# A key and value layer in split rounded products, with its convolution summed in PSUM and late modulation rows spread over four stages

**Profile.** How to read it: one execution, slowest core, us unless ns; L and a number is a source line. 1 busy time by engine, 2 the same in 40 slices (tenths; PEclk the granted TensorE clock), 3 DMA queues, 4 the chain that set the end, 5 groups by cost and what they waited for, 6 DMA issues and landing times. The chain is left out here.

```text
span 4380.8 us, 70242 instructions
## 1 busy us (share of the span) xinstructions
PE 4246.8 (97%) x26191; PEld 3613.4 (82%) x26191; DVE 2891.2 (66%) x4957; ACT 1866.3 (43%) x2812; POOL 216.7 (5%) x532
## 2 busy tenths in 40 slices
PE   8999999999998999999999999999999999999999
PEld 1984444968998889888888888788888899999999
DVE  5549875777687665558876665555555567765746
ACT  1520000454763334444455555444444464454534
POOL 0000000000004630000000000000000100200000
PEclk9999999999999999999999999999999899999999
DMA  9457653437876335456655555666666444444454
GB/s 367 159 201 269 239 214 150 141 126 276 287 239 201 102 107 177 157 201 210 208 192 182 183 183 190 217 215 215 215 215 215 151 175 174 145 156 153 172 194 155
DMA packets 211398, 846.34 MB, mean 193 GB/s; under 512 B 67536, under 2 KB 105696, under 8 KB 122096
## 3 DMA queue, kind: packets, MB, share of 16 engines
q1 hardware_dynamic: 211184, 843.37, 55.2%
HBM read 792.85 MB, written 50.45 MB: 192 GB/s over the span
## 5 line engine op out<-in xcount | busy, mean ns | idle before, releaser
L2569 PE MATMUL bank<-rounded,rounded 128*128 128x512 f32 x2048 | 738.2, 403 | 7.6 <-DVE rounded L2715 7.6
L2571 PE MATMUL bank<-rounded,rounded 128*128 128x256 f32 x2048 | 574.3, 280 | 0.0
L3393 PE MATMUL bank<-rounded,rounded 128*128 128x256 f32 x1856 | 533.6, 288 | 9.2 <-DVE rounded L3639 6.0
L3394 PE MATMUL bank<-rounded,rounded 128*128 128x256 f32 x1856 | 526.0, 283 | 0.0
L3395 PE MATMUL bank<-rounded,rounded 128*128 128x256 f32 x1856 | 526.0, 283 | 0.0
L290 DVE TENSOR_TENSOR rounded<-arena,rounded 128x1024 fp32r<-128x1024 f32 x255 | 312.4, 1225 | 306.0 <-ACT rounded L283 306.0
L2569 PEld LDWEIGHTS bank<-rounded,rounded 128*128 128x128 f32 x2048 | 386.9, 189 | 95.3 <-issue 8.1
L3639 DVE TENSOR_TENSOR rounded<-arena,rounded 128x1024 fp32r<-128x1024 f32 x230 | 289.5, 1259 | 241.3 <-ACT rounded L3440 240.6
L205 PE MATMUL bank<-arena 128*128 128x512 f32 x1024 | 443.4, 595 | 2.3 <-PEq L101 2.3
L283 ACT ACTIVATE rounded<-arena 128x1024 fp32r<-128x1024 f32 x255 | 270.6, 1062 | 394.2 <-PE bank L2955 389.2
L2623 ACT ACTIVATE rounded<-arena 128x1024 fp32r<-128x1024 f32 x256 | 271.6, 1061 | 372.0 <-PE bank L2571 370.5
(11 more groups left out here) (499 smaller groups left out, 9164.7 us busy)
## 6 DMA issues: line engine op xcount, KB each, us to landing
arena<-in_w_in SPq DMA_DIRECT2D x244, 1024.0 KB, 4.8
arena<-in_peer_u SPq DMA_DIRECT2D x128, 1024.0 KB, 4.9
arena<-in_peer_v SPq DMA_DIRECT2D x128, 1024.0 KB, 4.8
arena<-in_w_mod SPq DMA_DIRECT2D x96, 1024.0 KB, 6.7
arena<-in_w_out SPq DMA_DIRECT2D x40, 1024.0 KB, 4.8
arena<-in_w_conv_out SPq DMA_DIRECT2D x16, 1024.0 KB, 4.9
arena<-in_w_dn_out SPq DMA_DIRECT2D x16, 1024.0 KB, 4.8
arena<-in_peer_w_q SPq DMA_DIRECT2D x16, 1024.0 KB, 5.3
```

Of the source, the lines that this page charges most:

```text
L2569: pe.matmul(k.ps[r][:], wh, flat(k.r(pair_slot + 2 * kt, 2)), start=(kt == 0), stop=False, skip_group_check=True)
L2571: mm = pe.matmul(k.ps[r][:, 0:L], wl, k.r(pair_slot + 2 * kt, 1)[:, 0, :], start=False, stop=(kt == KT - 1), skip_group_check=True)
L3393: pe.matmul(out, wh, hi(kt), start=(kt == 0), stop=False)
L3394: pe.matmul(out, wh, lo(kt), start=False, stop=False)
```

**Old kernel.**

| | before |
|---|---|
| median of 3 runs | 4380.95 us (4380.47 to 4385.95) |
| profiled execution, its own time | 4382.56 us |
| span of the profiled execution | 4380.8 us |
| TensorE busy | 4246.8 us (97%) |
| TensorE weight loads | 3613.4 us (82%) |
| VectorE busy | 2891.2 us (66%) |
| ScalarE busy | 1866.3 us (43%) |
| DMA queue 1 | 843.37 MB, 55.2% of 16 engines |

**Task.**

```python
mod  = split(silu(c) @ w_mod + b_mod, 6)           # w_mod: 2048 x 12288; mod: shift1, scale1, gate1, shift2, scale2, gate2
modc = split(silu(c_ctx) @ w_mod + b_mod, 6)
h  = rms_norm(x, norm1_g) * (1 + mod[1]) + mod[0]
hc = rms_norm(ctx, norm1_g) * (1 + modc[1]) + modc[0]

# token_mixer(h, hc): w_in is 2048 x (glu, q, k, v, z, a/b gates, branch gates)
glu_l, qkv_l, z_l, ab_l, br_l = split_in_proj(h @ w_in)
glu_c, qkv_c, z_c, ab_c, br_c = split_in_proj(hc @ w_in)   # of the context, k, v and ab are needed
# conv branch on h: 31 taps along rows of 64 tokens, per channel
a, gate = split(glu_l, 2)
u = dw_conv((a * sigmoid(gate)).reshape(4, 64, 2048), conv_w) + conv_b
y_conv = silu(layer_norm(u)) @ w_conv_out
# delta-net branch on q, k, v and the ab gates, both directions, starting from the context's state
y = (g_conv * y_conv + g_dn * y_dn) @ w_out

x = x + mod[2] * y
h = rms_norm(x, norm2_g) * (1 + mod[4]) + mod[3]
x = x + mod[5] * peer(h)                           # product-key experts
# a second block with its own weights follows
```

**Change tried.** The key and value stage is rewritten (`kv_stage`): its products become three rounded products of 512 columns over split weights, the tokens of both inputs lie split in memory from the first stage on, the convolution accumulates in PSUM (ScalarE writes the middle tap with the bias and copies the sum out), and the gate product moves in, also rounded. The later modulation rows are no longer all summed there: gate1 is summed in the first (glu) stage, scale2 in the key and value stage, shift2 in the output stage, and gate2 in the expert output stage, from a copy of its columns in another layout. The second split of the tokens in the conv stage is gone.

```diff
+class ModRows:
+    CH = 512
+    STEPS = 4 * KT
+    def __init__(self, k, sem, name, first, pieces, sums, bank):
+        self.k, self.first, self.pieces, self.sums, self.bank = k, first, pieces, sums, bank
+        self.piece_in = [sem(f"{name}_rows_in{r}") for r in range(2)]
+        self.stepped, self.summed, self.done = sem(f"{name}_row_added"), sem(f"{name}_rows_summed"), sem(f"{name}_set")
+    def piece(self, n):
+        return flat(self.k.t(self.pieces + 8 * (n % 2), 8))
+    def total(self, c):
+        return flat(self.k.t(self.sums + 2 * (c % 2), 2))
+    def load(self, sp, n):
+        if n >= 2:
+            sp.wait_ge(self.stepped, 4 * (n - 1))
+        sp.dma_start(self.piece(n), self.k.i["w_mod"][self.first + n]).then_inc(self.piece_in[n % 2], 16)
+    def step(self, dve, m):
+        k, c, kt = self.k, m // KT, m % KT
+        if m % 4 == 0:
+            dve.wait_ge(self.piece_in[(m // 4) % 2], 16 * (m // 8 + 1))
+        rows, gate = self.piece(m // 4)[:, (m % 4) * self.CH:(m % 4 + 1) * self.CH], k.silu_c[:, kt:kt + 1]
+        if kt == 0:
+            if c >= 2:
+                dve.wait_ge(self.summed, c - 1)
+            ins = dve.tensor_scalar(self.total(c), rows, gate, None, ALU.mult)
+        else:
+            dve.wait_ge(self.stepped, m)
+            ins = dve.scalar_tensor_tensor(out=self.total(c), in0=rows, scalar=gate, in1=self.total(c), op0=ALU.mult,
+                                           op1=ALU.add)
+        ins.then_inc(self.stepped, 1)
+    def columns(self, pe, c):
+        pe.wait_ge(self.stepped, KT * (c + 1))
+        for m in range(4):
+            mm = pe.matmul(self.bank[:, 4 * c + m:4 * c + m + 1], self.total(c)[:, m * P:(m + 1) * P],
+                           self.k.ones[:, 0:1], start=True, stop=True)
+        mm.then_inc(self.summed, 1)
+    def finish(self, dve, at):
+        k, b = self.k, COL_AT["b_mod"][0]
+        dve.wait_ge(self.summed, 4)
+        dve.tensor_tensor(k.mod_x[:, at:at + 16], self.bank[:, 0:16], k.cols[:, b + at:b + at + 16],
+                          ALU.add).then_inc(self.done, 1)
...
+    def quad(self, kt):
+        return 32 + 4 * kt if kt < 8 else 128 + 4 * kt
...
+        gate1 = ModRows(k, sem, "gate1", 32, 144, 132, k.ps[6])
...
+                for n in range(16):
+                    if j == max(3, (ROW_AT[max(0, 4 * n - 4)] + 1) // 2 + 1):
+                        gate1.load(sp, n)
-            load_next(k, sp, following, None, s + tiles)
+                for n in range(16):
...
+                for c in range(4):
+                    if i == ROW_AT[KT * c + KT - 1] + 2:
+                        gate1.columns(pe, c)
...
+            def context_high(t):
+                act.wait_ge(c_done, t + 1)
+                act.activation(k.r(k.quad(t) + 1, 1)[:, 0, :], tile(CONTEXT, t), ACT.Copy).then_inc(c_high, 1)
...
+                for m in range(64):
+                    if ROW_AT[m] == i:
+                        gate1.step(dve, m)
             glu(15)
+            gate1.finish(dve, 32)
...
+def kv_stage(k, w, following):
...
+    PAIRS = KT // 2
+    TAPS = WIDTH - 1
+    CONV = PAIRS * TAPS * 2
+    ROWS = ModRows.STEPS
+    middle = WIDTH // 2
+    taps = [q for q in range(WIDTH) if q != middle]
+    conv_by = lambda i: CONV * min(i + 1, 62) // 62
+    row_by = lambda i: ROWS * min(i + 1, 60) // 60
+    pair_end = lambda g: next(i for i in range(halves) if conv_by(i) >= 2 * TAPS * (g + 1))
+    chunk_end = lambda c: next(i for i in range(halves) if row_by(i) >= KT * (c + 1))
+    src = k.t(64, 16).rearrange("p s (r w) -> p s r w", w=ROWW)
+    sums = lambda g: k.ps[(5, 7)[g % 2]]
+    tap_at = lambda t, q: flat(k.t(192, 2))[:, t * WIDTH + q:t * WIDTH + q + 1]
+    b0 = COL_AT["conv_b"][0]
+    wab, wab_high, wab_low = k.t(136, 4), k.r(128, 4), k.r(132, 4)
+    gate_w = lambda part, kt: flat((wab_high, wab_low)[part])[:, 64 * kt:64 * kt + 64]
...
+        rows = ModRows(k, sem, "scale2", 64, 144, 196, k.ps[4])
...
+            def gate_product():
+                pe.wait_ge(wab_lo, 1)
+                out = k.ps[6][0:64, :]
+                for kt in range(KT):
+                    pe.matmul(out, gate_w(0, kt), k.both_tokens(0, kt), start=(kt == 0), stop=False)
+                    pe.matmul(out, gate_w(0, kt), k.both_tokens(1, kt), start=False, stop=False)
+                    pe.matmul(out, gate_w(1, kt), k.both_tokens(0, kt), start=False, stop=(kt == KT - 1))
+            for i in range(halves):
+                j, q = i // 2, i % 2
+                if q == 0 and j >= 4:
+                    pe.wait_ge(k.tile_out, e0 + j - 3)
+                pe.wait_ge(k.lo_done, 2 * (s + j) + q + 1)
+                out = k.ps[j % 4][:]
+                for m in range(8):
+                    wh, wl = (k.staged(p, q)[:, m * P:(m + 1) * P] for p in range(2))
+                    kt = 8 * q + m
+                    pe.matmul(out, wh, k.both_tokens(0, kt), start=(kt == 0), stop=False)
+                    pe.matmul(out, wh, k.both_tokens(1, kt), start=False, stop=False)
+                    mm = pe.matmul(out, wl, k.both_tokens(0, kt), start=False, stop=(kt == KT - 1))
+                mm.then_inc(k.half_done, 1)
+                if i == 5:
+                    gate_product()
+                for c in range(4):
+                    if i == chunk_end(c) + 2:
+                        rows.columns(pe, c)
...
+            def high(j, q):
+                if q == 0:
+                    act.wait_ge(k.raw_loaded[j % 2], 16 * ((s + j) // 2) + 16)
+                act.wait_ge(k.half_done, 2 * (s + j) + q - 1)
+                act.activation(k.staged(0, q), k.raw(j % 2)[:, q * 1024:(q + 1) * 1024], ACT.Copy).then_inc(k.hi_done, 1)
+            def evacuate(j):
+                act.wait_ge(k.half_done, 2 * (s + j + 1))
+                if j == 24:
+                    act.wait_ge(wab_lo, 1)
+                act.copy(flat(k.t(80 + 2 * j, 2)), k.ps[j % 4][:]).then_inc(k.tile_out, 1)
+            def first_taps(g):
+                if g >= 2:
+                    act.wait_ge(conv_kept, g - 1)
                 for a in range(2):
+                    t = 2 * g + a
+                    act.activation(sums(g)[:, L * a:L * a + L], k.t(64 + t, 1)[:, 0, :], ACT.Identity,
+                                   bias=k.cols[:, b0 + t:b0 + t + 1], scale=tap_at(t, middle)).then_inc(first_tap, 1)
+            def keep(g):
+                act.wait_ge(conv_step, 2 * TAPS * (g + 1))
+                act.copy(flat(k.t(64 + 2 * g, 2)), sums(g)[:]).then_inc(conv_kept, 1)
...
+            act.wait_ge(k.taps_in, 32)
+            first_taps(0)
+            for i in range(halves + 1):
+                high(i // 2, i % 2)
+                if i == 0:
+                    first_taps(1)
+                    act.wait_ge(wab_in, 16)
+                    act.activation(wab_high, wab, ACT.Copy).then_inc(wab_hi, 1)
+                if i % 2 and i > 1:
+                    evacuate(i // 2 - 1)
+                for g in range(PAIRS - 1):
+                    if i == pair_end(g) + 1:
+                        keep(g)
+                        if g + 2 < PAIRS:
+                            first_taps(g + 2)
+            evacuate(tiles - 1)
+            keep(PAIRS - 1)
...
+            def tap(n):
+                g, m, a = n // (2 * TAPS), n % (2 * TAPS) // 2, n % 2
+                t, shift = 2 * g + a, taps[m] - middle
+                if m == 0:
+                    dve.wait_ge(first_tap, t + 1)
+                else:
+                    dve.wait_ge(conv_step, n - 1)
+                lo, hi = max(0, -shift), ROWW - max(0, shift)
+                o = sums(g)[:, L * a:L * a + L].rearrange("p (r w) -> p r w", w=ROWW)[:, :, lo:hi]
+                x = src[:, t, :, lo + shift:hi + shift]
+                dve.scalar_tensor_tensor(out=o, in0=x, scalar=tap_at(t, taps[m]), in1=o, op0=ALU.mult,
+                                         op1=ALU.add).then_inc(conv_step, 1)
+            dve.wait_ge(k.taps_in, 32)
+            taps_done = rows_done = 0
+            for i in range(halves + 1):
+                low(i // 2, i % 2)
+                if i == 0:
+                    dve.wait_ge(wab_hi, 1)
+                    dve.tensor_tensor(wab_low, wab, wab_high, ALU.subtract).then_inc(wab_lo, 1)
+                if i == halves:
+                    break
+                while taps_done < conv_by(i):
+                    tap(taps_done)
+                    taps_done += 1
+                while rows_done < row_by(i):
+                    rows.step(dve, rows_done)
+                    rows_done += 1
+                if i == halves - 1:
+                    rows.finish(dve, 64)
+                    dve.wait_ge(rows.done, 1)
+                    dve.scalar_tensor_tensor(out=k.gain2[:], in0=k.mod_x[:, 64:80], scalar=1.0, in1=k.col("norm2_g"),
+                                             op0=ALU.add, op1=ALU.mult).then_inc(scale_set, 1)
...
-                    pe.matmul(out, wh, hi(kt), start=(kt == 0), stop=False)
```

(235 more changed lines are left out.)

59 lines of the change are left out of this document (35 added, 24 removed).

**Outcome.** The edit hardly moved the run time (-0.19%).

| | before | after |
|---|---|---|
| median | 4383.56 us (20 runs) | 4374.42 us (20 runs, 4364.73 to 4382.92) |
| ratio after/before | | 0.9981, 95% interval 0.9975 to 0.9987 |
| span of the profiled execution | 4380.8 us | 4362.9 us (its own time 4364.73 us) |
| TensorE busy | 4246.8 us | 4172.1 us |

The kernel is faster by 0.2%, 8 to 9 us of the 78 that were forecast.

The account below looks back on a forecast made before the run. TensorE was taken to bound the key and value stage, with VectorE keeping up. The terms -87 - 14 + 1 + 7 + 5 + 10 gave -78 us, so 4303 us, range 4275 to 4342.

Parts of the forecast that it names:

- Key and value stage: Key and value stage: TensorE sets the end; with three rounded products per plain one it takes 368 us, a gain of 87.
- VectorE keeps up with it: Key and value stage: taps, row steps and low parts take VectorE at most 340 us, still under TensorE's 368.
- The way to the other side: Key and value, glu, output stages: PSUM taps at 0.6 us, VectorE 414 us, stalls 73 us, about 4400 us; slower 0.04.
- Gate product out of the conv stage: Conv stage: taking the plain gate product out gains 13.9 us, entered as -14.
- Small stalls and column sums in the glu and the output stage: Glu and output stages: 3.7 us per group of 16 column sums, entered as +7, and small stalls of 10 us in all.
- the split at the next stage's head: Head of the key and value stage: splitting the first weights costs about 3 us, partly regained in the query stage.
- The tail of the expert output stage: After the expert output loop: a chain of column sums plus a wait adds about 5 us.
- Expert output loop: Loop of the expert output stage: no term for its row loads and steps; only the tail was charged, about 5 us.

**Why the prediction was wrong.**

**The main cause.** The order of the loads in the expert output stage was never priced. The change puts the sum of the last modulation vector (gate2) into this stage's loop: once per group of four weight tiles SyncE waits for a 1.28 us step on VectorE, issues a 512 KB row load, and then issues the next 1 MB weight load. That load comes too late: ScalarE waited for a weight tile 31 times, 103.7 us in all, where it had waited once, 3.8 us. The stage grew from 706.2 to 767.1 us, and with the row loads and steps left out of the loop it took 709.4 us and the kernel 4311.7 us, ratio 0.9835, against 0.9981 for the change as it is. So about 64 us of a 72 us gain were given back there, and the rest of the change came within 6 us of the 78 that were forecast.

**Key and value stage, forecast 368 us: right.** The forecast priced a rounded product of 512 columns by the spacing of such products, 0.230 us, and not by their mean duration of 0.39 us, which overlaps. The stage took 365.8 us instead of 455.1. A plain product of 512 columns, two records each, cost 443.4/512 = 0.87 us and three rounded ones cost 0.69 us:

```profile
L205 PE MATMUL bank<-arena 128*128 128x512 f32 x1024 | 443.4, 595 | 2.3 <-PEq L101 2.3
```

The Trainium skill, in "FP8 and Floating Point Precision", section "TensorE Precision Notes", counts four passes for a true FP32 product. The traces come near to it: 0.87 us is 3.8 times the 0.230 us of one rounded product.

**VectorE keeps up with it, at most 340 us: right.** It was busy 293 us of 365.8, and the taps that read and write PSUM had a median of 450 ns, where those of the kernel before, with all operands in SBUF, had a mean of 445. The way to the other side, taps at 0.6 us, didn't come (its terms add up to 4412 us, and not to about 4400).

**Gate product out of the conv stage, -14 us: nearly right.** The stage became 10.9 us shorter.

**Small stalls and column sums in the glu and the output stage, 17 us: right.** They grew by 11.2 (with the split at the next stage's head, forecast 3) and 8.1 us. The tail of the expert output stage, forecast +5: the stretch from its last product to the second block's first went from 27.4 us (3428.8 to 3456.2) to 32.3 us (3408.0 to 3440.3), with 3.75 us of that the 32 records of the new column sums.

**Expert output loop, forecast 0: wrong, by 61 us.** This is the step that failed. The forecast counted only the tail of this stage, as if a 1.28 us step on a half-idle VectorE and 16 MB more on DMA engines that were 62% busy were free. As busy shares they are. But each weight buffer is reloaded just in time: before, ScalarE took a tile 5.76 us after its load was issued, and the load landed in 4.8 us. With about 1 us of slack, what counts is when that one load is issued and what stands ahead of it. Three runs separate the parts. With the row load issued behind a weight load instead of ahead of it, and nothing else changed, the stage took 728.4 us and the kernel 4330.4 us (ratio 0.9881): the same transfers and steps cost about a third as much. With the step replaced by a no-operation, the weight load was issued on time but behind the row transfer, reached ScalarE 7.9 us after its issue, and the stage took 764.1 us. With the transfer cut to 8 KB and the step kept, the weight load went out 1.95 us after its buffer was free, and the stage took 749.1 us. So the wait and the transfer each suffice. VectorE's time as such is a small part, 3 us by the run without the steps, and the amount of data isn't the main cause either. The Trainium skill says in "DMA: Bandwidth & Descriptors", section "Queues, rings and completion order", that on each DMA engine descriptors are consumed in ring order; the run with the transfer alone agrees, with 7.9 us from issue to use where a weight load usually landed in 4.8.

The same mistake stands once more after the loop: the last row load waited for the last step of the group before it. With only the loop's row loads moved, the weight load behind this last one went out 12.5 us after its predecessor instead of about 5.5. With the last one moved too the stage took 722.1 us and the kernel 4325.0 us (ratio 0.9854). Of the 13 us that remain over the run without rows, the trace gives about 6 to low parts that the row step holds up on VectorE and about 8 to waits for weight tiles loaded behind a row load; no run takes these two apart.

**What to carry to other kernels.**

Before adding a load to a loop that streams weights, measure the time from the issue of a weight load to its use, and subtract how long it takes to land: that slack, not the busy share of the DMA engines, is what the new load may use. Put the new load and any wait of its own right behind a weight load, never ahead of one, and look at the peeled iterations after the loop too. Price every stage that the diff touches, those with small edits as well, by the interval of one iteration.

**What was unexpected.**

Two delays of the same load hardly added: 58 us with the transfer alone, 43 us with the wait alone, 61 us with both. In the shown groups the tile came 8.0 us after its buffer was free with the transfer alone (3021.11 to 3029.15), 7.1 us with the wait alone (3017.97 to 3025.08) and 7.3 us with both (3022.26 to 3029.60), against the 5.9 us at which it was wanted before. Why both together don't come out later was not tried. One difference stands in the traces: with the transfer alone the row load went out 4.3 us after the weight load ahead of it (3015.82 to 3020.11), before such a load has landed; with both it went out 6.7 us after it (3016.96 to 3023.62).
